# Combining the experts' rows over VectorE and GpSimd, with the addition to the tokens one tile later

## The diff under test

The gate's multiplication moves to GpSimd, where it follows the ten gathers of the layer. VectorE sums tile t, then adds the gated tile t-1 to the tokens. In layer 0 the norm that follows in the loop is that of tile t-2 instead of t-1, and the copy that of tile t-3 instead of t-2; what is left of both comes after the loop. ScalarE's and TensorE's instructions stay as they are.

```diff
+        yg_sum = sem("yg_sum")
+        yg_gated = sem("yg_gated")
...
+                pool.wait_ge(g_loaded, (32, 96)[layer])
+                for t in range(NT):
+                    y0 = yg[t][0:rows[t], 0, :]
+                    pool.wait_ge(yg_sum, NT * layer + t + 1)
+                    g.tensor_tensor(y0, y0, mod[0:rows[t], 2, t // TP, :], ALU.mult).then_inc(yg_gated, 1)
...
+                def add(t):
+                    dve.wait_ge(yg_gated, NT * layer + t + 1)
+                    r = rows[t]
+                    V.tensor_tensor(x[0:r, t, :], x[0:r, t, :], yg[t][0:r, 0, :], ALU.add).then_inc(combined, 1)
+
                 for t in range(NT):
                     if layer == 0 and t == 1:
                         stage_ada(5)
-                    r, s = rows[t], t // TP
+                    r = rows[t]
                     dve.wait_ge(yg_scaled, NT * layer + t + 1)
                     y0, y1 = yg[t][0:r, 0, :], yg[t][0:r, 1, :]
-                    link(V.scalar_tensor_tensor(out=y0, in0=y1, scalar=wts[0:r, 1, t:t + 1], in1=y0,
-                                                op0=ALU.mult, op1=ALU.add))
-                    link(V.tensor_tensor(y0, y0, mod[0:r, 2, s, :], ALU.mult))
-                    V.tensor_tensor(x[0:r, t, :], x[0:r, t, :], y0, ALU.add).then_inc(combined, 1)
-
+                    V.scalar_tensor_tensor(out=y0, in0=y1, scalar=wts[0:r, 1, t:t + 1], in1=y0,
+                                           op0=ALU.mult, op1=ALU.add).then_inc(yg_sum, 1)
+                    if t:
+                        add(t - 1)
+                    if layer == 0 and t >= 3:
+                        copy_transposed(1, hT, [t - 3])
                     if layer == 0 and t >= 2:
-                        copy_transposed(1, hT, [t - 2])
-                    if layer == 0 and t:
-                        norm_tile(2, 3, t - 1)
+                        norm_tile(2, 3, t - 2)
+                add(TS)
...
+            copy_transposed(1, hT, [TP - 2])
+            norm_tile(2, 3, TP - 1)
             norm_tile(2, 3, TS)
             copy_transposed(1, hT, [TP - 1])
```

## What the kernel has to compute

```python
for layer in range(DEPTH):
    sh1, sc1, g1, sh2, sc2, g2 = _adaln(c, ada_w[layer], ada_b[layer], 6)
    ...
    x = x + g1[:, None, :] * y
    h = _modulate(x, norm_g[layer, 1], sh2, sc2)
    x = x + g2[:, None, :] * _moe(h, w_router, b_router, w_gate[layer], w_up[layer], w_down[layer])

def _moe(...):
    ...
    for e in range(N_EXPERTS):
        act = jax.nn.silu(h @ w_gate[e]) * (h @ w_up[e])
        term = combine[..., e:e + 1] * (act @ w_down[e])   # combine: non-zero for two experts of a token
        y = term if y is None else y + term
    return y
```

## Where the time went without the edit

| what | value |
|---|---|
| TensorE matmul busy | 1130.8 us, 82% |
| VectorE busy | 412.1 us, 30% |
| ScalarE busy | 238.6 us, 17% |
| GpSimd busy | 189.3 us, 14% |
| VectorE on one 128x1024 tile: sum (L1902), gate (L1904), addition (L1905) | 1.28, 1.23, 1.23 us |
| VectorE, norm of one tile (L1670, L1671, L1674); copy of four transposed blocks (L1679) | 0.16 + 1.28 + 1.22 us; 0.69 us |
| ScalarE, scaling of one tile (L1413); copy of four transposed blocks (L1304) | 1.15 us; 0.60 us |
| first sum to end of last addition, layer 0 | 517.9 to 546.2 us |
| first sum to end of last addition, layer 1 | 1364.85 to 1383.5 us |

### Its profile

How to read it: one execution, slowest core, us unless ns; L and a number is a source line. 1 busy time by engine, 2 the same in 40 slices (tenths; PEclk the granted TensorE clock), 3 DMA queues, 4 the chain that set the end, 5 groups by cost and what they waited for, 6 DMA issues and landing times.

```text
span 1385.9 us, 12310 instructions
## 1 busy us (share of the span) xinstructions
PE 1130.8 (82%) x4632; PEld 548.1 (40%) x4632; DVE 412.1 (30%) x880; ACT 238.6 (17%) x499; POOL 189.3 (14%) x322
## 2 busy tenths in 40 slices
PE   3898189999999675999995997779709999999990
PEld 0455044444443223444552444534404344344340
DVE  3644700000000019264135663323460101000005
ACT  2121010101010004112123662201201010010011
POOL 6100210000000020000014761210030000000002
PEclk8897689999999896999997998999858999999995
DMA  9999778999999955311524005954345899998925
GB/s 362 382 403 398 307 224 337 426 359 373 422 349 379 385 179 175 114 61 64 191 61 146 24 1 162 336 194 192 140 151 199 348 427 341 384 413 317 375 99 208
DMA packets 55609, 360.67 MB, mean 260 GB/s; under 512 B 7235, under 2 KB 7731, under 8 KB 37036
## 3 DMA queue, kind: packets, MB, share of 16 engines
q1 hardware_dynamic: 34112, 285.79, 52.7%
q0 software_dynamic: 19904, 73.58, 15.3%
q10 hardware_dynamic: 1532, 0.49, 0.1%
HBM read 330.26 MB, written 34.29 MB: 263 GB/s over the span
## 4 chain that ended last, share of the span: by engine, by line
PE 74%; DVE 9%; DMA 7%; POOL 4%; issue 3%; ACT 2%; SPq 0%; ACTq 0%; POOLq 0%; DVEq 0%
PE pb L906 30%; PE pb L1090 16%; PE pb L908 9%; PE pb L817 2%; PE pb L900 2%; DMA ring<-in_ada_w_dram 2%; POOL ring L781 2%; PE pb L847 2%; DMA h<-in_ada_w_dram 2%; DMA ring<-in_w_down_dram 2%; PE pb L1039 1%; POOL xs_d L683 1%; PE pb L1182 1%; DVE h L1866 1%; PE pb L1024 1%
## 5 line engine op out<-in xcount | busy, mean ns | idle before, releaser
L906 PE MATMUL pb<-ring,h 128*128 128x512 f32 x640 | 290.8, 604 | 19.7 <-DVE h L1866 19.7
L1090 PE MATMUL pb<-ring,hT_raw 128*128 128x512 f32 x512 | 226.9, 601 | 1.2 <-DVE hT_raw L1679 0.8
L906 PEld LDWEIGHTS pb<-ring,h 128*128 128x128 f32 x640 | 120.1, 193 | 163.2 <-issue 163.2
L906 PE MATMUL pb<-ring,hT_raw 128*128 128x512 f32 x320 | 145.7, 609 | 14.3 <-DMA ring<-in_w_down_dram 12.9
L1090 PEld LDWEIGHTS pb<-ring,hT_raw 128*128 128x128 f32 x512 | 97.3, 193 | 117.8 <-issue 116.1
L1880 DVE COPY hT_raw<-pb 128x512 f32<-128x512 f32 x26 | 18.0, 692 | 394.3 <-PE pb L906 304.5
L906 PEld LDWEIGHTS pb<-ring,hT_raw 128*128 128x128 f32 x320 | 61.6, 195 | 95.3 <-issue 81.6
L715 POOL DMA_DIRECT2D ys_d<-hT_raw x26 | 14.0, 540 | 589.5 <-DVE hT_raw L1880 589.5
L908 PE MATMUL pb<-ring,h 128*64 128x512 f32 x384 | 86.4, 596 | 5.9 <-DVE h L1866 5.9
L817 PE MATMUL pb<-ring,cT 128*32 128x512 f32 x416 | 56.0, 673 | 22.4 <-DMA ring<-in_ada_w_dram 22.4
L1874 DVE TENSOR_TENSOR h<-pb,h 128x512 f32<-128x512 f32 x26 | 18.0, 692 | 183.6 <-PE pb L906 145.6
(11 more groups left out here) (333 smaller groups left out, 1157.6 us busy)
## 6 DMA issues: line engine op xcount, KB each, us to landing
ring<-in_w_up_dram SPq DMA_DIRECT2D x32, 2048.0 KB, 11.7
ring<-in_w_down_dram SPq DMA_DIRECT2D x32, 2048.0 KB, 11.5
ring<-in_w_gate_dram SPq DMA_DIRECT2D x32, 2048.0 KB, 9.8
ring<-in_ada_w_dram SPq DMA_DIRECT2D x20, 2048.0 KB, 11.5
ys_d<-hT_raw POOLq DMA_DIRECT2D x26, 512.0 KB, 10.2
h<-xs_d POOLq DMA_DIRECT2D x20, 512.0 KB, 13.8
ring<-in_kv_ada_w_dram SPq DMA_DIRECT2D x4, 2048.0 KB, 10.5
ring<-in_w_kvf_dram SPq DMA_DIRECT2D x4, 2048.0 KB, 13.1
```

The source lines that it names most:

```text
L906: return T.matmul(bank[:, :], lhs, rhs[0], start=start, stop=stop)
L1090: last = T.matmul(bank[:, :], hT[:, k, col[t]:col[t] + P], w[:, k * 512:(k + 1) * 512], start=(k == 0), stop=(k == KC - 1))
```

## On the chip

Slower: a run takes 1.8% more time than it did.

The kernel with the change takes 1411.41 us (median of four runs, 1410.54 to 1412.94), against 1387.1 us of the kernel before beside it: ratio 1.0177, 95% interval 1.0159 to 1.0194. It is slower by 24.3 us.

The account below looks back on a forecast made before the run. It took the tokens' combination, between the experts' last product and what needs its result, as bounding. Blocked: 1387 + 17 + 8.5 = 1413 us; not blocked: 1387 + 10 - 1 = 1396; it predicted 1411, range 1394 to 1418.

Parts of the forecast that it names:

- The exclusion: Both layers' combination: GpSimd's product and VectorE's two-input operations hold each other up; chance 0.7; 1413 us if so, 1396 if not.
- 17 us: Layer 0's loss if the engines block each other: 10 us, with 2.3 us on top in each of three rounds.
- The late start: Layer 0: no gated tile before 524.9 us, behind GpSimd's gathers; first addition ends near 526.2 us instead of 521.7.
- ScalarE's ring: Layer 0: ScalarE waits for VectorE's norm inside each pass, about 10.3 us against 7.0; first projection near 547.5 instead of 537.4.
- Layer 1 was forecast at 8.5 us: Layer 1, engines blocking: 22 us plus handoffs from 1369.5, end near 1392, 8.5 us lost; otherwise 0.9 us gained.
- busy TensorE afterwards doesn't give back: After layer 0's first projection: the 10 us lost there without blocking is not recovered by TensorE, which is busy.
- the case that came true: Both layers, engines blocking each other: 1387 + 17 + 8.5 = 1413 us; the not blocked case was 1396.

## Looking back

### Why the prediction was right, and where it wasn't

The forecast was 1411 us and slower; measured were 1411.4. The main cause is the one forecast: moving the gate's product to GpSimd, whose reads of SBUF exclude VectorE's two-input operations. With VectorE's new order but the product left on VectorE the kernel took 1.0037 of the time before, with the whole change 1.0177: about 19 of the 24 us come with the engine and 5 with the order. Of the 19, the traces show 12 as time for which the engines held each other up: 5.3 us before the first projection of layer 0 and 6.9 in layer 1. The rest is mostly the products' later start and the end of the kernel. The exclusion isn't the only price of the move: with the product on GpSimd and VectorE in its old order the engines took turns, nothing was held, and the kernel still lost 15.4 us: VectorE waits 2.35 us for a product that it had made in 1.23, the first product comes behind the gathers, and the end comes 2.3 us later.

In layer 0 the prediction had 17 us. The first projection came 15.9 us later and the third 16.7. The 15.9 are three terms, by the traces: 5.5 us until the first addition is issued, 5.3 of held operations, and 5.1 of the new order behind the first addition (as much as it cost there with the product left on VectorE).

The exclusion. The prediction gave it a chance of 0.7 with no row that showed it. It is shown: when a GpSimd product had begun first, sums, additions and norms of VectorE took 2.6 to 3.4 us instead of 1.2 to 1.3, and with zero fills of the same length in the products' place in layer 1 all of them took 1.2 to 1.3, and that stretch went from 25.2 to 18.3 us. Before the first projection of layer 0 three operations were stretched, by 2.1, 1.9 and 1.3 us: 5.3 us in all, where the prediction had three times 2.3, or 6.9. Only the first was hit by a whole product; the others were issued when the product had already run for a part, since VectorE's small reciprocal, or its copy out of PSUM, filled the time. The Trainium skill, "SBUF — State Buffer", section "Who interferes with whom", says that a VectorE instruction with two SBUF inputs contends with a GpSimd instruction that reads SBUF and not with one that only writes it; both halves agree with these traces, 3.36 us beside products and 1.22 us beside fills.

The late start. The first product had to wait behind ten gathers on GpSimd's queue; the prediction made of that 4.5 us of delay for the first addition. Counted from the last expert's copy, the addition was issued 21.8 us later instead of 16.3, a delay of 5.5. The added 1.0 us is the gathers' own: two of them were held by VectorE's sums, and the last ended 1.1 us later than before. Of the 5.5, the order has 1.5 (with the product left on VectorE the first addition was issued after 17.8 us), and the gathers and the longer product have 4.0. No run issued the products ahead of the gathers, so this term is read from the traces and not tested.

ScalarE's ring. The prediction said that each pass of layer 0 becomes serial, 10.3 us instead of 7.0, because ScalarE copies the tile that VectorE norms in the same pass. With the new order and the product left on VectorE the pass was 9.3 to 9.9 us, with the change 11.2. Moving ScalarE's copies one pass later as well brought the first projection 3.2 us forward without GpSimd, and 5.0 to 5.7 with it. The mechanism is right; its size was put too high, two passes of 3.3 us more where 5.1 us were measured, of which 3.2 are ScalarE's wait and the rest, by the trace, VectorE's idle until ScalarE has scaled the third tile. (4.5 us and two passes of 3.3 are 11; the prediction wrote 10.)

Layer 1 was forecast at 8.5 us and lost 6.6. The prediction let products, additions and the last three sums follow each other strictly from the end of the gathers, 22 us and handoffs. They did follow each other so, but took 20.4 us, because an operation that was held ends 1.1 us after the other engine, sooner than its full length, and the handoffs cost next to nothing.

The term that the prediction had at nothing is the end of the kernel. It came 4.7 instead of 2.4 us after the last addition: GpSimd's queue is drained 5.7 to 5.8 us after its last instruction, in each of the five profiles in which GpSimd works to the end, and what follows the last addition is 4.7 us in all of them; in the three in which it doesn't, it is 2.4.

The prediction also said that "busy TensorE afterwards doesn't give back" what layer 0 loses. The runs don't decide this. From the third projection to the last expert of layer 1 the changed kernel was 2.9 us faster than before in one profile and 1.9 in another; with the product left on VectorE in the new order it was 2.9 us, with the product on GpSimd in the old order 2.6, and with ScalarE's copies moved too and the product on VectorE 0.0. Yet the device times show no such gain clear of their spread: the losses in layer 0, layer 1 and at the end are 16.7 + 6.6 + 2.3 = 25.6 us, the measured loss is 24.3, and its interval reaches from 22.1 to 26.9. In the first profile of the change 1.7 us of the 2.9 lie in one stretch of 92 us and 1.3 in the 37 after it. These are the rows of the two stretches, of the kernel before in the first fence and of the changed kernel in the second (window; us, busy us and instructions by engine, granted clock, DMA share, GB/s):

```profile
756.40:848.40 92.00, 82.83 (x448) 43.82 (x448) 52.73 (x187) 56.10 (x170) 54.23 (x65) 0.94 0.10 26
848.40:885.30 36.90, 27.56 (x130) 19.06 (x132) 11.49 (x41) 7.34 (x14) 8.46 (x14) 0.86 1.01 327
```

```profile
775.00:865.30 90.30, 81.14 (x448) 43.30 (x448) 52.75 (x187) 56.08 (x170) 54.21 (x65) 0.96 0.10 26
865.30:900.90 35.60, 26.28 (x130) 17.95 (x132) 11.36 (x41) 7.34 (x14) 8.51 (x14) 0.90 1.01 323
```

The same instructions, and TensorE is granted more clock: 0.96 against 0.94, and 0.90 against 0.86. With the product on GpSimd and VectorE in its old order these two stretches were as before, and 2.5 us were gained later. Why the clock was granted so, and whether the idle of layer 0 has to do with it, stays open.

So the forecast's closeness is in part luck. Its sum for the case that came true was 1413; that it named 1411 has no reason in it. Layer 1 at 1.9 us too much and the end at 2.3 too little nearly cancel.

### What to carry to other kernels

Count an operation as moved off an engine only if the receiving engine can run beside it: VectorE operations with two inputs in SBUF and GpSimd operations that read SBUF took turns here, so 1.2 us freed on one became 2.3 us on both. And even where they only took turns by dependence, the move cost 15.4 us. When the order of one engine is shifted by a tile, shift every engine that waits for it, or the waits close into a ring (3.2 of the 6.6 us that the order cost at the first projection here). Look also at what the receiving engine has queued before the new work (ten gathers) and at the end of the kernel after it.

### What the runs showed of the hardware that was not expected

GpSimd's queue drains late: its last instruction ended at 1404.4, 1396.7, 1397.8 and 1395.2 us in four kernels, and the queue was drained at 1410.1, 1402.4, 1403.5 and 1401.0, 5.7 to 5.8 us later in each. The last was a multiplication in three of them and a fill in the fourth. Where the last instruction is an early gather it costs nothing (before the change it ended at 1369.4 and the queue was drained at 1377.2, of 1385.9 us); near the end it sets the end.

VectorE's sums also hold the issue of indexed gathers. A gather takes GpSimd 0.94 us; the one at 519.14 us, inside the sum that ran from 518.80 to 520.08, took 1.75 and ended 0.8 us after that sum, and in the kernel before one at 1365.59 took 1.35, until 0.8 us after a sum's end at 1366.13. A gather issued only 0.09 us after a sum's start, in the kernel with ScalarE's copies moved, was not held (0.86 us). That the gather's reading of its row indices is what waits is an inference; no run isolated it, and no row has a gather issued early in an addition, which would tell whether those hold it too. The Trainium skill, "SBUF — State Buffer", section "Who interferes with whom", reports `tensor_tensor` as not stalling DMA; here it is the form with a scalar, and these gathers read indices from SBUF.
